# First token block of the MLP made inside the merge phase, up projection ahead of the phase barrier, latent windows of 510 and 346 tokens

### Which function is being tuned?

```python
def trunk_layer(x, mod, ...):
    ...
    mix, k, v = token_mixer(h, ...)            # ends in: merged @ w_out
    x = x + gate1 * mix                        # "x1" in the kernel
    h = rmsnorm(x, w_norm2) * (1.0 + scale2) + shift2
    up = dwconv(h @ w_up, w_ffn_dw)            # centred, width 3, along tokens
    ff = (silu(up[..., :D_FF]) * up[..., D_FF:]) @ w_down
    return x + gate2 * ff, k, v                # then rmsnorm(x, w_final_norm)
```

### What does the change do?

Four new steps in phase 3, spread over its last two groups of steps, make `h2T` of the first 512 tokens; phase 4 no longer does. TensorE leaves the barrier out at the end of phase 3 and waits for it at chunk 2 of phase 4. The latent windows are six of 510, two of 346 and one of 344 tokens.

```diff
+def alloc_early(sb):
+    e.h2T, e.xn, e.st, e.st2, e.ta0 = ...      # these tiles were in alloc_p4
 def alloc_p3(sb, ps, wap, wcp):
     b.cvo = [sb(f"cvo{i}", [128, 4, 512], F32) for i in range(2)]
+    xe = Arena(sb.nc, "xe", sb.at - 16384)
+    b.xe = [xe(f"xe{i}", [128, D], F32) for i in range(4)]      # over cvo
+    b.pT = [ps(f"pT3{i}", [128, 8, 128], BF16) for i in range(2)]
+EARLY = [8 * (NG - 1) + d for d in (3, 5, 7, 9)]
+def early_at(q, lag):
+    return EARLY[q] + lag
 # p3_sync
+    def load_early(q):
+        if q == 0:
+            Y.wait_ge(k.cvT_done, 4 * NG)
+            Y.wait_ge(k.st_x1[0], 32)
+            Y.wait_ge(k.st_x1[1], 32)
+        Y.dma_start(out=b.xe[q][:], in_=k.x1_scr[q * 128:(q + 1) * 128, :]).then_inc(k.ld_q[q], 16)
...
+            if g == NG - 1 and d % 2 == 0:
+                load_early(d // 2)
 # p3_scalar: square_early(q) at early_at(q, 0), modulate_early(q) at early_at(q, 4)
 # p3_gpsimd: root_early(q) at early_at(q, 1)
 # p3_vector: norm_early(q) at early_at(q, 2); c.A2 is made at its start
 # p3_tensor
+    def turn_early(q):
+        T.wait_ge(k.xn4_done, q + 1)
+        if q >= 2:
+            T.wait_ge(k.h2_done, q - 1)
+        for kk in range(8):
+            last = T.transpose(out=b.pT[q % 2][:, kk, :], in_=k.early.xn[q % 2][:, kk * 128:(kk + 1) * 128], identity=c.identb[:])
+        last.then_inc(k.xT4_done, 1)
...
+            for q in range(4):
+                if 8 * g + d == early_at(q, 3):
+                    turn_early(q)
-    phase_end(T, k, 3)
+    T.drain().then_inc(k.phase_done, 1)
+def latent_windows():
+    sizes = [510] * 6 + [346, 346, 344]
+    return [(sum(sizes[:i]), w) for i, w in enumerate(sizes)]
 def p4_windows():
-    for a in range(0, TS, 510):
-        W = min(510, TS - a)
+    for a, W in latent_windows():
 # p4_sync, p4_gpsimd, p4_tensor, p4_scalar, p4_vector: the steps of p4_in(0) ahead of the loop are gone
 # p4_tensor
     T.wait_ge(k.ld_wu, 16 * NPRE)
+    T.wait_ge(k.t12_done, 8 * NG)
...
             n = NCH_FF * wi + j
+            if n == 2:
+                T.wait_ge(k.phase_done, 5 * 3)
 # p4_scalar, square_in
-            S.wait_ge(k.ld_xh, 16 * (n + 1))
+            S.wait_ge(k.ld_xh, 16 * (n - 3))
```

More of the change, by code:

```diff
@@ L665 @@
 NSTEP = 64 * 18 + 16 * 2
+NUNIT = 80
 def p2_part(u, s):
@@ L1349, in p2_vector @@
     phase_end(V, k, 2)
+def alloc_early(sb):
+    e = Names()
+    e.h2T = sb("h2T", [128, 8, 512], BF16)
+    e.xn = [sb(f"xn4_{i}", [128, D], BF16) for i in range(2)]
+    e.st = sb("st4", [128, 3, 2], F32)
+    e.st2 = sb("st4b", [128, 3, 2], F32)
+    e.ta0 = sb("ta0", [128, 512], F32)
+    return e
 def alloc_p3(sb, ps, wap, wcp):
@@ L1429, in p3_gpsimd, with root_early @@
 def p3_gpsimd(nc, k):
-    G, b = nc.gpsimd, k.p3
+    G, b, e, c = nc.gpsimd, k.p3, k.early, k.c
+    def root_early(q):
+        i = q % 2
+        G.wait_ge(k.sq4_done, q + 1)
+        G.tensor_scalar(out=e.st[:, 1, i:i + 1], in0=e.st[:, 0, i:i + 1], scalar1=1.0 / D, scalar2=EPS, op0=ALU.mult, op1=ALU.add).then_inc(k.root4_done, 1)
+        G.wait_ge(k.root4_done, 2 * q + 1)
+        if q >= 2:
+            G.wait_ge(k.xn4_done, q - 1)
+        G.tensor_tensor(out=e.st[:, 2, i:i + 1], in0=e.st[:, 1, i:i + 1], in1=c.nhalf[:, 0:1], op=ALU.pow).then_inc(k.root4_done, 1)
     for g in range(NG + 1):
@@ L1444, in p3_gpsimd @@
                 G.tensor_tensor(out=b.x1t[tt % 2][:], in0=b.x1t[tt % 2][:], in1=b.xt[tt % 2][:], op=ALU.add).then_inc(k.x1_done, 1)
+            for q in range(4):
+                if n == early_at(q, 1):
+                    root_early(q)
     phase_end(G, k, 3)
@@ L1480, in p3_tensor @@
                 out(g - 1, d)
-    phase_end(T, k, 3)
+            for q in range(4):
+                if 8 * g + d == early_at(q, 3):
+                    turn_early(q)
+    T.drain().then_inc(k.phase_done, 1)
 def p3_scalar(nc, k):
-    S, c, b = nc.scalar, k.c, k.p3
+    S, c, b, e = nc.scalar, k.c, k.p3, k.early
     def silu(g):
@@ L1499, in sigm, with square_early, modulate_early @@
         S.activation(out=b.sg[n % 4][:], in_=b.gr[n % 6][:], func=AF.Sigmoid).then_inc(k.sg_done, 1)
+    def square_early(q):
+        i = q % 2
+        S.wait_ge(k.ld_q[q], 16 * (NUNIT // 4 + 1))
+        if q >= 2:
+            S.wait_ge(k.xT4_done, q - 1)
+            S.wait_ge(k.root4_done, 2 * (q - 2) + 1)
+        S.activation(out=e.xn[i][:], in_=b.xe[q][:], func=AF.Square, accum_out=e.st[:, 0, i:i + 1]).then_inc(k.sq4_done, 1)
+    def modulate_early(q):
+        S.wait_ge(k.xT4_done, q + 1)
+        if q == 0:
+            S.wait_ge(k.a2_done, 1)
+        for kk in range(8):
+            last = S.activation(out=e.h2T[:, kk, q * 128:(q + 1) * 128], in_=b.pT[q % 2][:, kk, :], func=AF.Identity,
+                                scale=c.A2[:, 0, kk:kk + 1], bias=c.modT[:, 24 + kk, 0:1])
+        last.then_inc(k.h2_done, 1)
     silu(0)
@@ L1503, in p3_scalar @@
         sigm(n)
-    for g in range(NG):
+    for g in range(NG + 1):
         for d in range(8):
@@ L1510, in p3_scalar @@
                 silu(g + 1)
+            for q in range(4):
+                if n == early_at(q, 0):
+                    square_early(q)
+                if n == early_at(q, 4):
+                    modulate_early(q)
     phase_end(S, k, 3)
@@ L1534, in out, with norm_early @@
                         in1=k.rows.G1b[:, s, half * 512:(half + 1) * 512], op=ALU.mult).then_inc(k.x1_gate, 1)
+    def norm_early(q):
+        V.wait_ge(k.root4_done, 2 * q + 2)
+        V.tensor_scalar(out=k.early.xn[q % 2][:], in0=b.xe[q][:], scalar1=k.early.st[:, 2, q % 2:q % 2 + 1], scalar2=None, op0=ALU.mult).then_inc(k.xn4_done, 1)
+    for s in range(2):
+        last = V.scalar_tensor_tensor(out=c.A2[:, s, :], in0=c.modT[:, 32:40, s], scalar=1.0, in1=c.colsA[:, C_WN2:C_WN2 + 8], op0=ALU.add, op1=ALU.mult)
+    last.then_inc(k.a2_done, 1)
     for g in range(NG + 1):
@@ L1541, in p3_vector @@
                 out(g - 1, d)
+            for q in range(4):
+                if 8 * g + d == early_at(q, 2):
+                    norm_early(q)
     phase_end(V, k, 3)
@@ L1551, in alloc_wup_first, with alloc_p4 @@
     return sb("wup_first", [128, NPRE, 8, 256], BF16)
-def alloc_p4(sb, ps):
+def alloc_p4(sb, ps, e):
     b = Names()
@@ L1559, in alloc_p4 @@
     b.xh = sb("xh", [128, D], F32)
[L1560 to L1563, removed]
+    b.st, b.st2, b.xn, b.h2T = e.st, e.st2, e.xn, e.h2T
+    b.ta = [e.ta0, sb("ta1", [128, 512], F32)]
     b.tb = [sb(f"tb{i}", [128, 512], F32) for i in range(2)]
@@ L1567, in alloc_p4 @@
     b.x2 = [sb(f"x2_{i}", [128, D], F32) for i in range(2)]
-    b.st2 = sb("st4b", [128, 3, 2], F32)
     b.pT = [ps(f"pT4{i}", [128, 8, 128], BF16) for i in range(2)]
@@ L1633, in store @@
         Y.dma_start(out=k.y_out[tok:tok + nm, :], in_=b.x2[n % 2][0:nm, :]).then_inc(k.st_y[n % 2], 16)
-    load_in(p4_in(0), 0)
     Y.dma_start(out=b.WFb[:], in_=k.w_final_norm.partition_broadcast(128)).then_inc(k.ld_wf, 16)
-    for q in range(1, 4):
-        load_in(p4_in(0), q)
     for wi in range(len(ws)):
@@ L1692, in root_out @@
         G.tensor_tensor(out=b.st2[0:nm, 2, e:e + 1], in0=b.st2[0:nm, 1, e:e + 1], in1=c.nhalf[0:nm, 0:1], op=ALU.pow).then_inc(k.rooty_done, 1)
-    for q in range(4):
-        root_in(p4_in(0), q)
     for wi, w in enumerate(ws):
@@ L1750, in down @@
         last.then_inc(k.dn_mm, 1)
-    for q in range(4):
-        turn(p4_in(0), q)
     T.wait_ge(k.ld_wu, 16 * NPRE)
+    T.wait_ge(k.t12_done, 8 * NG)
     for wi, w in enumerate(ws):
@@ L1820, in silu @@
         S.activation(out=b.ta[n % 2][:, 0:W], in_=b.ta[n % 2][:, 0:W], func=AF.Silu).then_inc(k.silu_done, 1)
[L1822 to L1830, removed]
     for wi, w in enumerate(ws):
@@ L1903, in side_tap @@
         return V.scalar_tensor_tensor(out=out, in0=src, scalar=c.colsC[:, ch:ch + 1], in1=out, op0=ALU.mult, op1=ALU.add)
[L1905 to L1909, removed]
     V.wait_ge(k.ld_wf, 16)
@@ L2007, in build_nc @@
             k.p3 = alloc_p3(at3, psum(ph), k.p2.wap, k.p2.wcp)
-        assert at3.at <= SB1 - NPRE * 4096, at3.at
-        assert at3.at <= SB1 - NPRE * 4096, at3.at
+        common = Arena(nc, "common", SB1 - NPRE * 4096 - 14464)
+        assert at3.at <= common.at, at3.at
+        k.early = alloc_early(common)
+        assert common.at <= SB1 - NPRE * 4096, common.at
         at4 = Arena(nc, "p4", rows.at - 8192)
         with contextlib.ExitStack() as ph:
-            k.p4 = alloc_p4(at4, psum(ph))
-        assert at4.at <= SB1 - NPRE * 4096, at4.at
+            k.p4 = alloc_p4(at4, psum(ph), k.early)
+        assert at4.at <= SB1 - NPRE * 4096 - 14464, at4.at
         for phase in (
```

### Where does the old version spend its time?

How to read it: one execution, slowest core, us unless ns; L and a number is a source line. 1 busy time by engine, 2 the same in 40 slices (tenths; PEclk the granted TensorE clock), 3 DMA queues, 4 the chain that set the end, 5 groups by cost and what they waited for, 6 DMA issues and landing times.

```text
span 3665.3 us, 106128 instructions; the slowest of 8 cores (3633.4 to 3665.3 us)
## 1 busy us (share of the span) xinstructions
PE 3334.2 (91%) x41048; PEld 1978.0 (54%) x41048; DVE 1807.0 (49%) x3150; ACT 2148.5 (59%) x3124; POOL 1108.9 (30%) x1253
## 2 busy tenths in 40 slices
PE   7999959999989999899999699649999999998898
PEld 6555436666666666566677344324444444444443
DVE  0655214444444444333343355336676667765665
ACT  1666637777766777677777544235545555553553
POOL 0100012323223132331322277513333333333233
PEclk9999979999999999999999899879999999998899
DMA  8767683334333342632221599722111111111011
GB/s 189 148 143 155 156 165 97 95 93 122 71 87 98 81 133 72 109 82 70 65 58 34 165 308 307 243 99 69 41 42 63 64 52 47 52 53 53 30 58 41
DMA packets 265572, 376.76 MB, mean 103 GB/s; under 512 B 49102, under 2 KB 195370, under 8 KB 263994
## 3 DMA queue, kind: packets, MB, share of 16 engines
q1 hardware_dynamic: 242570, 320.64, 30.8%
q0 software_dynamic: 22512, 49.34, 7.7%
HBM read 287.19 MB, written 134.08 MB: 115 GB/s over the span
## 4 chain that ended last, share of the span: by engine, by line
PE 61%; ACT 12%; issue 9%; POOL 8%; DMA 5%; DVE 4%; SPq 1%; POOLq 0%; ACTq 0%; DVEq 0%
PE pO L1111 10%; PE pD L1749 10%; PE pS L1092 9%; PE pX L1129 8%; POOL actT L1707 6%; ACT PT L1212 6%; PE pM L55 4%; PE pa L55 3%; PE pb L55 3%; ACT ta L1841 2%; ACT ta L1820 2%; PE pX L1140 2%; PE pq L55 2%; PE pv L55 2%; PE pk L55 2%
## 5 line engine op out<-in xcount | busy, mean ns | idle before, releaser
L1212 ACT ACTIVATE PT<-pS 128x1024 bf16<-128x1024 f32 x1152 | 1108.3, 1025 | 433.1 <-PE pS L1092 432.3
L1111 PE MATMUL pO<-Vh,PT 64*128 64x129 bf16 x16384 | 665.6, 220 | 40.2 <-issue 30.7
L1111 PEld LDWEIGHTS pO<-Vh,PT 64*128 64x128 bf16 x16384 | 531.2, 96 | 51.8 <-issue 45.4
L1092 PE MATMUL pS<-qTt,kTh 64*128 64x128 bf16 x8192 | 418.6, 221 | 61.5 <-ACT PT L1212 37.2
L1707 POOL TENSOR_TENSOR actT<-ta,tb 128x510 bf16<-128x510 f32 (+2 forms) x242 | 284.1, 1174 | 483.3 <-ACT ta L1820 394.0
L1749 PE MATMUL pD<-wdn,actT 128*128 128x512 bf16 (+2 forms) x1804 | 401.1, 381 | 4.5 <-POOL actT L1707 4.5
L1903 DVE SCALAR_TENSOR_TENSOR ta<-pa,colsC,ta 128x510 f32<-128x510 f32 (+2 forms) x484 | 339.1, 701 | 108.0 <-ACT ta L1841 81.1
L1092 PEld LDWEIGHTS pS<-qTt,kTh 64*128 64x128 bf16 x8192 | 265.7, 96 | 233.5 <-issue 229.6
L1841 ACT ACTIVATE ta<-pa,colsC 128x510 f32<-128x510 f32 (+2 forms) x242 | 157.1, 649 | 375.9 <-POOL actT L1707 305.4
L1903 DVE SCALAR_TENSOR_TENSOR tb<-pb,colsC,tb 128x510 f32<-128x510 f32 (+2 forms) x484 | 337.6, 698 | 28.7 <-ACT tb L1841 2.0
L1129 PE MATMUL pX<-hTw,wg 128*128 128x512 bf16 x1280 | 339.7, 389 | 2.9 <-issue 1.6
(11 more groups left out here) (185 smaller groups left out, 4680.5 us busy)
## 6 DMA issues: line engine op xcount, KB each, us to landing
xt<-xs SPq DMA_DIRECT2D x40, 512.0 KB, 8.4
g_scr<-gt SPq DMA_DIRECT2D x160, 128.0 KB, 1.9
gr<-g_scr SPq DMA_DIRECT2D x80, 256.0 KB, 7.7
x3t<-xs SPq DMA_DIRECT2D x40, 512.0 KB, 6.6
x_scr<-x1t SPq DMA_DIRECT2D x40, 512.0 KB, 4.6
xh<-x_scr SPq DMA_DIRECT2D x39, 512.0 KB
xc<-gluT_scr SPq DMA_DIRECT2D x128, 135.0 KB, 3.4
wr<-w_ada SPq DMA_DIRECT2D x32, 512.0 KB, 6.7
```

The costliest lines, as they stand in the source:

```text
L1092: last = T.matmul(b.pS[n % 2][:, a, t * 128:(t + 1) * 128], lhsT=keys(u, nt * ss + t)[a * 64:(a + 1) * 64, :], rhs=b.qTt[u % 4][a * 64:(a ...
L1111: last = T.matmul(b.pO[:, r, a * VW:a * VW + 129], lhsT=b.PT[n % 4][64 * r:64 * r + 64, a * 512 + t * 128:a * 512 + (t + 1) * 128], rhs=va ...
L1212: S.activation(out=b.PT[n % 4][:], in_=b.pS[n % 2][:].rearrange("p a q -> p (a q)"), func=AF.Exp, scale=0.125).then_inc(k.exp_done, 1)
```

### What were the times without the change?

| | before |
|---|---|
| time, median of 3 runs | 3666.33 us |
| profiled execution, span of its slowest core (5) | 3665.3 us |
| spans of the eight cores | 3633.4 to 3665.3 us |
| TensorE busy | 3334.2 us, 91% |
| ScalarE / VectorE / GpSimd busy | 2148.5 / 1807.0 / 1108.9 us |
| chain that ended last | PE 61%, ACT 12%, issue 9%, POOL 8% |
| phase 4 begins | about 2359 us from the span's start |

### Did it help?

Change in run time: -2.8%.

| | before | after |
|---|---|---|
| time, median | 3670.55 us over the three runs above and a fourth of 3968.13 us; 3666.33 us without it | 3562.26 us (4 runs, 3553.27 to 3564.43) |
| ratio of the times | | 0.9719, 95% interval 0.9696 to 0.9742 |
| profiled execution, span of its slowest core | 3665.3 us (core 5) | 3551.7 us (core 3) |
| TensorE busy | 91% | 94% |
| merge, first to last output matmul | 262.2 us | 264.0 us |

In some executions of any kernel here the cores of one half of the chip, or of both, ran at a lower granted clock and took some per cent longer, as in the fourth run; the ratios leave such executions out, and of the kernel with the new windows alone only cores 0 to 3 are used, since its other four did so in the profiled execution.

The account below looks back on a forecast made before the run. The prediction took TensorE to bound the kernel before and after, except in two stretches. From 3666 us it subtracted 68 for the first and 30 for the second, giving 3568 us, range 3550 to 3592.

Parts of the forecast that it names:

- First stretch: Between the merge's last output matmul and the first up matmul: early loads, norms, transposes and modulation, plus two chunks, save 68 us.
- the 32 transposes: In the merge, whose steps are full on TensorE: transposes for the early token block add 4 us.
- The step that failed: Before the change, between merge and MLP: token loads share the DMA with 12 MB of weights, the last for 32.20 us.
- the strongest way to the other side: In the merge: late early loads hold it at four tiles, giving back over 110 us, about 3680 us; slower 0.02.
- Second stretch: Latent windows at the end: three short ones take 258 us against 288.5 for two full and the 16-token one, 30 saved.
- VectorE alone sets the pace: Up chunks of a short window: four taps with gaps take 2.5 us against TensorE's 2.3, so 22 chunks take 55 us.

### Why was the prediction right, and where a step of it was not?

The forecast was 3568 us, 98 us less than before; measured were 3562.26 us, a ratio of 0.9719 (0.9696 to 0.9742).

**The main cause.** TensorE stood nearly idle in two stretches, and the change closes both. Between the merge and the MLP 78.9 us lay from the last output matmul to the first up matmul; 0.9 us are left. With the first token block made in the merge and the up projection started ahead of the barrier, but the old windows kept, the kernel took 0.9803 of the time before, 68.6 us less by its stages. The 16-token window, with the border to the next, took 56.5 us; with the new windows alone the kernel took 0.9907, 27.2 us less by its stages. Together the stages that the diff touches are 96.6 us shorter.

**First stretch, 68 us forecast, 68.6 measured.** The parts were off by little: the 32 transposes lengthen the merge by 1.8 us, not 4 (eight of them span 0.61 us there, against 1.01 at the lower clock before), and chunk 2 begins 14.8 us after the merge's last matmul on core 5, where 15 were forecast. Not forecast was that after its 7.28 us wait TensorE runs chunk 2 slower: its two halves begin 3.36 and 2.21 us before the next instead of 1.73, which costs 2.1 us. The sum hardly felt it, as before the change chunk 0, behind the gap, paid nearly the same: it took 5.3 us instead of 3.45, mean of the cores.

**The step that failed: why the last tile came late.** The prediction put ScalarE's 32.20 us wait for the last token tile before the change down to loads that share the DMA with 12 MB of weights. For most of this wait that was wrong: what made it long was that the tile's load has 127 rows. With 128 rows loaded in their place and nothing else changed, under the same weights, the wait was 7.70 us and the gap 23.4 us shorter. In the kernel before, the 127 rows came in at 26 GB/s once the weights were in, and at half of that while the last weights shared the rate; sharing accounts for about 12 of the 32 us, as an estimate from those rates. The Trainium skill, "DMA: Bandwidth & Descriptors", section "Why a DMA increments its semaphore by 16 and not by 1", says how many engines a DMA runs on: the largest number up to 16 that divides the slowest dimension on both sides, so one engine for 127 partitions. The trace agrees: once alone, the load kept 6.3% of the sixteen engines' time busy, a sixteenth, and its 26 GB/s are about a fourteenth of the 350 to 390 that all engines moved just before the weights ended. The sum did not suffer, since the new block reads four tiles of 128 rows and leaves that load out whatever its cause. But 23 of the 69 us could have been had by one more row. And the strongest way to the other side, that the early loads in the merge land as late as that one and hold the merge up, had little ground: none of the early loads has 127 rows, they landed 5.3 to 7.8 us after issue, and the merge grew by 1.8 us.

**The chunks ahead of the barrier.** The prediction counted chunk 2 from VectorE's first taps, which was right, but did not say what follows: the two chunks run ahead of the barrier then bring almost nothing. With TensorE kept at the barrier the stretch from the last output matmul to the end took 0.6 us more. Chunk 2 began 1.9 us later there, but the changed kernel ran it slowly behind its wait, and chunk 4 began at 24.4 us in both. What holds chunk 2 in the changed kernel is VectorE, which on core 5 waits until 5.3 us after the barrier for weights that it needs only at the first output tile. With that wait moved to the first output tile, the same two chunks are worth 6.0 us, and the stretch from the last output matmul to the end is 6.4 us shorter than in the changed kernel.

**Second stretch, 30 us forecast, 27.2 to 28.0 measured.** The second figure is what the new windows added to the kernel with the early block. A window of 346 took 87.4 us, not 86: 57.3 for the 22 up chunks against 55, 30.0 for the down part with its transposes against 31 with the border. A tap took 576 ns, as read off a line between 233 and 748 (580). The forecast that VectorE alone sets the pace, at 2.5 us a chunk, is half right. In the first of these windows on core 3, 13 of 21 chunks began 2.36 to 2.39 us before the next, which is TensorE's own pace and makes 51.9 of the 57.3 us; five took 2.58 to 2.70 us, near the forecast. Three took 3.6 to 3.9 us, where VectorE also normed a token or output tile; the longest of those waits was 1.39 us, while the last output tile of the window before was normed. The waits behind VectorE make most of the rest:

```profile
L1979 DVE SCALAR_TENSOR_TENSOR ta<-pa,colsC,ta 128x346 f32<-128x346 f32 x88 | 50.7, 576 | 9.3 <-ACT ta L1917 4.1 <-DVE ta L1979 0.5
...
L55 PE MATMUL pa<-h2T,wup 128*128 128x348 bf16 x192 | 32.2, 310 | 5.0 <-DVE ta L1979 4.7
...
L55 PE MATMUL pa<-h2T,wup_first 128*128 128x348 bf16 x160 | 26.8, 311 | 3.0 <-DVE ta L1979 2.8
```

These are groups by shape of core 3 after. Ahead of the two TensorE groups stand 8.0 us of idle time, in two windows.

**What stays open.** The medians differ by 104 us (3666.33 to 3562.26) and the touched stages by 96.6; the interval holds both. The mean span of the eight cores is steadier from execution to execution: 3654.5 us before (3650.7 to 3658.7, seven executions of the kind that the ratios use) and 3545.4 after (3539.6 to 3549.5, four), 109 us less, so some 12 us lie in no stage that the diff touches. In the two profiled executions such a difference stands in the attention phase, whose code is the same: from its first score matmul to its last output matmul it took 1537.5 us before and 1524.1 after. With the 128-row load alone, too, the times fell by 26 us at least and the stages by 23.5. The phases ahead of the merge ended up to 49 us apart between cores and executions of the same code (2049 to 2098 us), and nothing here was run to say why; no part of that is claimed for the change, but that it has none is not shown either.

### What carries over to other kernels?

Price an idle stretch between two phases by what ends it, wait by wait, and ask of each wait whether its length fits the bytes: the longest one here was mostly a shape, and less a shared queue. A window of 16 tokens pays the fixed costs of a full one, so spread the remainder over several windows. Work put ahead of a barrier is worth something only if nothing behind the barrier, such as a wait for a constant that is needed much later, holds its consumer.

### What did the runs show of the hardware?

- A load of 127 rows of 4 KB moved 26 GB/s once it was alone, with 6.3% of the sixteen engines' time busy, and half of that while weights shared the rate; it ended a wait of 32.20 us. The same with 128 rows ended a wait of 7.70 us, with weights in flight all the while (2.22 MB of them and 0.52 MB of the load in the 8.4 us from its issue to the end of the wait).
- TensorE's granted clock was 0.50 in the last 52 us of the gap before (core 5), the lower of its two levels (1.2 GHz), while it was busy 2.62 us of them. After an idle time of 7.28 us eight matmuls of 511 columns spanned 3.57 us, after one of 1.43 us 1.89 us; after waits of 2.3 to 3.6 us some cores ran slower and one, at 2.8 us, did not. The Trainium skill, "TensorE: Matmul & The Clock Gate", section "What's actually happening", has throttled as the default state, which activity releases; the traces agree with it.
- In the 16-token window a chunk took about 1.05 us where the engines kept step, against 3.45 for 510 tokens, and the window with its border cost half of a full one for a thirty-second of the tokens.
